# A third probability buffer in attention, and the recurrence's preparation between the output gate's projections

### Which function is being tuned?

```python
def sink_softmax(s, sink):
    m = jnp.maximum(jnp.max(s, axis=-1, keepdims=True), sink)
    p = jnp.exp(s - m)
    return p / (jnp.sum(p, axis=-1, keepdims=True) + jnp.exp(sink - m))
...
    s = jnp.einsum('bcqhgd,bckhd->bchgqk', q_r, kb)
    s = s - slopes * dist[:, None, None]
    p = sink_softmax(s, sink)
    o_r = jnp.einsum('bchgqk,bckhd->bcqhgd', p, vb)
```

```python
    q_dec = q_c * jnp.exp(b_cum)
    k_inv = k_c * jnp.exp(-b_cum)
    k_end = k_c * jnp.exp(b_last - b_cum)
    a = jnp.where(causal, jnp.einsum('bnchd,bnshd->bnhcs', q_dec, k_inv), 0.0)
    o_intra = jnp.einsum('bnhcs,bnshv->bnchv', a, v_c)
    def step(state, inp):
        q_n, k_n, v_n, dec_n = inp
        o_n = jnp.einsum('bchd,bhdv->bchv', q_n, state)
        state = dec_n[..., None] * state + jnp.einsum('bchd,bchv->bhdv', k_n, v_n)
        return state, o_n
...
    o = o * norm_g * jax.nn.silu(r)      # r: a projection of the input, the output gate
```

### What was edited?

Two edits that have nothing to do with each other.

First, `prob` gets three buffers, each of rows of 208 columns where they had 256. The index of `prob` is n % 3 everywhere (front, exponentials, back, transposes), the statistics stay at two buffers. `front(n)` waits for the transposes of step n - 3, and `front(2)` for none.

```diff
+PROBS = 3
-        prob_at = take(2 * GQ * 256)
-        prob = prob_at.rearrange("p (b j n) -> p b j n", b=2, j=GQ)
+        prob_at = take(PROBS * GQ * (P + SIDE))
+        prob = prob_at.rearrange("p (b j n) -> p b j n", b=PROBS, j=GQ)
...
-                if n >= 2:
-
-                    dve.wait_ge(tp_full, tp_at[("p", n - 2)] + 1)
+                if n >= PROBS:
+
+                    dve.wait_ge(tp_full, tp_at[("p", n - PROBS)] + 1)
```

Second, the preparation of the recurrence is put between the five gate projections on TensorE, and between the five Silus and gains on ScalarE and VectorE. No instruction is added or taken away. On TensorE:

```diff
-            for m in range(TILES + 1):
-                g_project(m + 11, m % 4, U_GR + 4 * (m // 4))
-
-            pe.wait_ge(dec_done, GH)
-            for h in range(GH):
-                last = nc.tensor.transpose(bank[0:META, 0, h * P:(h + 1) * P], kinv[:, h, SEQ:L], ident[:])
-            last.then_inc(kt_full, 1)
...
-            g_scores(0)
+            for m in range(TILES + 1):
+                g_project(m + 11, m % 4, U_GR + 4 * (m // 4))
+                if m == 0:
+                    meta_keys()
+                elif m < 3:
+                    meta_state(2 * m - 2)
+                    meta_state(2 * m - 1)
+                elif m == 3:
+                    g_scores(0)
```

`meta_keys` is the four transposes with their wait, `meta_state(h)` one product of the meta tokens; it waits for the copy to `rbuf`, and from h = 2 on for VectorE's scaling of state h - 2. On ScalarE and VectorE:

```diff
             for m in range(TILES + 1):
                 r_gate(m)
-                if m:
+                if m == 0:
+                    act.wait_ge(kt_full, 1)
+                    nc.scalar.activation(rbuf[0:META, 0:GH * P], bank[0:META, 0, :], ACT.Copy).then_inc(ktok_done, 1)
+                else:
                     store_r(m - 1)
+                if m == TILES - 1:
+                    k_tokens(0)
...
+            keys_to_end(0)
+            r_norm(0)
+            for m in range(1, 3):
+                r_norm(m)
+                first_state(2 * m - 2)
+                first_state(2 * m - 1)
+            r_norm(3)
             causal_scores(0)
             keys_to_end(1)
+            r_norm(4)
+            for u in range(U_GO, U_GO + 4):
+                split_lo(u)
```

More of the change, by code:

```diff
@@ L139, in build_trunk @@
         vside = take(TILES * 256).rearrange("p (t n) -> p t n", t=TILES)
-        dist = take(TILES * 256).rearrange("p (t n) -> p t n", t=TILES)
-        prob_at = take(2 * GQ * 256)
-        prob = prob_at.rearrange("p (b j n) -> p b j n", b=2, j=GQ)
+        dist = take(TILES * (P + SIDE)).rearrange("p (t n) -> p t n", t=TILES)
+        prob_at = take(PROBS * GQ * (P + SIDE))
+        prob = prob_at.rearrange("p (b j n) -> p b j n", b=PROBS, j=GQ)
         tpose = take(KD * P).rearrange("p (k n) -> p k n", k=KD)
@@ L1243, in r_gate @@
                 nc.scalar.activation(r_piece(m), bank[:, 6 + (m + 1) % 2, :], ACT.Silu).then_inc(gv_out, 1)
-            for m in range(TILES + 1):
-                r_gate(m)
-                if m:
-                    store_r(m - 1)
-            for u in range(U_GO, U_GO + 4):
-                split_hi(u)
-            act.wait_ge(kt_full, 1)
-            nc.scalar.activation(rbuf[0:META, 0:GH * P], bank[0:META, 0, :], ACT.Copy).then_inc(ktok_done, 1)
             def k_tokens(n):
@@ L1273, in store_h3 @@
                 act.dma_start(h3_d[cols(t), :], zrow[:, t % 2, :]).then_inc(h_stored[t % 2], 16)
-            k_tokens(0)
             for n in range(GM):
@@ L1426, in front @@
                     slope = 2.0 ** (-8.0 * (head(g, j) + 1) / NH)
-                    last = nc.vector.scalar_tensor_tensor(out=prob[:R, b, j, 0:W], in0=dist[:R, dt, 0:W],
+                    last = nc.vector.scalar_tensor_tensor(out=prob[:R, n % PROBS, j, 0:W], in0=dist[:R, dt, 0:W],
                                                           scalar=-slope, in1=ps_s[:R, j, 0:W], op0=ALU.mult,
@@ L1431, in front @@
                 dve.wait_ge(s_read, n + 1)
-                mark(nc.vector.tensor_reduce(st[:, 0:4], prob[:R, b, :, 0:W], X, ALU.max))
+                mark(nc.vector.tensor_reduce(st[:, 0:4], prob[:R, n % PROBS, :, 0:W], X, ALU.max))
                 settle()
@@ L1450, in back @@
                 for j in range(GQ):
-                    last = nc.vector.tensor_scalar(prob[:R, b, j, 0:W], prob[:R, b, j, 0:W], st[:, 4 + j:5 + j],
+                    last = nc.vector.tensor_scalar(prob[:R, n % PROBS, j, 0:W], prob[:R, n % PROBS, j, 0:W], st[:, 4 + j:5 + j],
                                                    None, ALU.mult)
@@ L1889, in r_norm @@
                                         ALU.mult).then_inc(r_ready, 1)
-            for m in range(TILES + 1):
-                r_norm(m)
-            for u in range(U_GO, U_GO + 4):
-                split_lo(u)
             def keys_to_end(n):
@@ L2130, in p_transpose @@
                         w = min(P, width(t) - P * b)
-                        last = nc.tensor.transpose(ps_t[:w, 2 * j + b, 0:R], prob[:R, n % 2, j, P * b:P * b + w],
+                        last = nc.tensor.transpose(ps_t[:w, 2 * j + b, 0:R], prob[:R, n % PROBS, j, P * b:P * b + w],
                                                    ident[:R, :R])
@@ L2452, in _, with meta_keys, meta_state @@
                     last.then_inc(qk_full, 1)
-            for m in range(TILES + 1):
-                g_project(m + 11, m % 4, U_GR + 4 * (m // 4))
-            pe.wait_ge(dec_done, GH)
-            for h in range(GH):
-                last = nc.tensor.transpose(bank[0:META, 0, h * P:(h + 1) * P], kinv[:, h, SEQ:L], ident[:])
-            last.then_inc(kt_full, 1)
-            pe.wait_ge(ktok_done, 1)
-            for h in range(GH):
+            def meta_keys():
+                pe.wait_ge(dec_done, GH)
+                for h in range(GH):
+                    last = nc.tensor.transpose(bank[0:META, 0, h * P:(h + 1) * P], kinv[:, h, SEQ:L], ident[:])
+                last.then_inc(kt_full, 1)
+            def meta_state(h):
+                pe.wait_ge(ktok_done, 1)
                 if h >= 2:
```

8 lines of the change are left out of this document (5 added, 3 removed).

### Where does the old version spend its time?

How to read it: one execution, slowest core, us unless ns; L and a number is a source line. 1 busy time by engine, 2 the same in 40 slices (tenths; PEclk the granted TensorE clock), 3 DMA queues, 4 the chain that set the end, 5 groups by cost and what they waited for, 6 DMA issues and landing times.

```text
span 963.8 us, 14653 instructions
## 1 busy us (share of the span) xinstructions
PE 861.9 (89%) x5242; PEld 723.3 (75%) x5242; DVE 646.7 (67%) x1192; ACT 510.0 (53%) x786; POOL 153.8 (16%) x158
## 2 busy tenths in 40 slices
PE   5999799898879999997899999799888799999994
PEld 4999677676768777775788998588777688777762
DVE  5425776763849888888874552436558488888837
ACT  5323545554438888884124752225225288888820
POOL 1500002111411322220000000001222313232100
PEclk7999799989899999998999999799899999999998
DMA  9922100001658999998514421316025679999842
GB/s 282 252 89 88 44 2 26 22 24 45 205 185 284 376 361 364 367 361 314 168 50 137 152 88 66 109 44 214 27 88 171 237 242 369 372 366 356 333 184 98
DMA packets 75523, 182.21 MB, mean 189 GB/s; under 512 B 11584, under 2 KB 31248, under 8 KB 75456
## 3 DMA queue, kind: packets, MB, share of 16 engines
q1 hardware_dynamic: 57440, 136.40, 40.8%
q0 software_dynamic: 13824, 32.04, 9.4%
q10 hardware_dynamic: 4192, 12.91, 3.5%
HBM read 170.42 MB, written 27.39 MB: 205 GB/s over the span
## 4 chain that ended last, share of the span: by engine, by line
PE 54%; DMA 19%; DVE 18%; issue 5%; ACT 4%; ACTq 0%; SPq 0%; DVEq 0%; POOL 0%; POOLq 0%
DMA w_raw<-in_moe_w_gate_dram 15%; PE bank L2044 13%; PE bank L2046 13%; PE bank L2045 13%; DVE w_lo L1577 3%; PE bank L2131 2%; DVE w_lo L1346 1%; ACT xT_hi L1075 1%; DMA arena<-r_d 1%; DVE zrow L1502 1%; PE bank L2242 1%; PE bank L2173 1%; DVE ln_st L1493 1%; DMA arena<-h_d,idx 1%; ACT w_hi L1062 1%
## 5 line engine op out<-in xcount | busy, mean ns | idle before, releaser
L2044 PE MATMUL bank<-w_hi,xT_hi 128*128 128x512 f32 (+1 forms) x712 | 287.7, 404 | 8.4 <-DVE xT_lo L1741 3.8
L2046 PE MATMUL bank<-w_lo,xT_hi 128*128 128x512 f32 (+1 forms) x712 | 276.9, 389 | 0.0
L2045 PE MATMUL bank<-w_hi,xT_lo 128*128 128x512 f32 (+1 forms) x712 | 276.5, 388 | 0.0
L1577 DVE TENSOR_TENSOR w_lo<-w_raw,w_hi 128x1024 fp32r<-128x1024 f32 x182 | 216.8, 1221 | 8.3 <-ACT w_hi L1062 7.9
L1062 ACT ACTIVATE w_hi<-w_raw 128x1024 fp32r<-128x1024 f32 x182 | 189.8, 1060 | 31.0 <-DMA w_raw<-in_moe_w_gate_dram 15.5
L2044 PEld LDWEIGHTS bank<-w_hi,xT_hi 128*128 128x128 f32 x712 | 136.7, 192 | 36.0 <-DVE xT_lo L1741 4.3
L2046 PEld LDWEIGHTS bank<-w_lo,xT_hi 128*128 128x128 f32 x712 | 135.9, 191 | 28.8
L2045 PEld LDWEIGHTS bank<-w_hi,xT_lo 128*128 128x128 f32 x712 | 136.5, 192 | 24.2
L1346 DVE TENSOR_TENSOR w_lo<-w_raw,w_hi 128x1024 fp32r<-128x1024 f32 x64 | 81.5, 1317 | 58.0 <-ACT w_hi L959 58.0
L2044 PE MATMUL bank<-xT_hi,w_hi 128*128 128x264 f32 x304 | 88.8, 292 | 3.2 <-DVE xT_lo L1352 2.5
L2046 PE MATMUL bank<-xT_lo,w_hi 128*128 128x264 f32 x304 | 88.3, 291 | 0.0
(11 more groups left out here) (287 smaller groups left out, 1160.9 us busy)
## 6 DMA issues: line engine op xcount, KB each, us to landing
w_raw<-in_moe_w_gate_dram SPq DMA_DIRECT2D x64, 512.0 KB, 10.0
w_raw<-in_moe_w_up_dram SPq DMA_DIRECT2D x64, 512.0 KB, 10.2
w_raw<-in_moe_w_down_dram SPq DMA_DIRECT2D x64, 512.0 KB, 9.1
w_raw<-in_gla_w_in_dram SPq DMA_DIRECT2D x24, 512.0 KB, 7.4
arena<-y_d SPq DMA_DIRECT2D x16, 512.0 KB, 7.0
w_raw<-in_attn_w_in_dram SPq DMA_DIRECT2D x12, 512.0 KB, 7.4
h_d<-zrow ACTq DMA_DIRECT2D x10, 512.0 KB, 2.8
w_raw<-in_attn_w_out_dram SPq DMA_DIRECT2D x8, 512.0 KB, 9.3
```

The costliest lines, as they stand in the source:

```text
L1577: nc.vector.tensor_tensor(split_unit(w_lo, u), raw_unit(u), split_unit(w_hi, u).bitcast(F32), ALU.subtract).then_inc(lo_done, 1)
L2044: nc.tensor.matmul(acc, a_hi, b_hi, start=first, stop=False)
L2045: nc.tensor.matmul(acc, a_lo, b_hi, start=False, stop=False)
L2046: return nc.tensor.matmul(acc, a_hi, b_lo, start=False, stop=last)
```

### How fast was the old version?

| | us |
|---|---|
| median of 3 runs (966.69 to 970.64) | 969.16 |
| the profiled execution | 965.53 |
| its span | 963.8 |
| TensorE busy in the span | 861.9 (89%) |
| VectorE busy | 646.7 (67%) |
| ScalarE busy | 510.0 (53%) |
| GpSimd busy | 153.8 (16%) |

### What did the forecast say?

The prediction took TensorE's 14.02 us between dense work at the recurrence start, partly at half clock, as the bound; 10.8 + 1.8 + 1.3 = 13.9 us gave 955.3 us against the 969.16 median, range 950.5 to 960.5.

### Did it help?

Run time went down by 1.7%.

The changed kernel takes **950.95 us** (median of 4 runs, 950.12 to 952.35) against 968.06 us for the kernel before, measured beside it (4 runs, 966.69 to 970.64). The ratio is 0.9833, interval 0.9813 to 0.9853, so 16 us or 1.7% faster (the medians lie 17.1 us apart). The forecast was 955.3 us with a range of 950.5 to 960.5: the sign and the order of size are as forecast, and the gain is 2 to 3 us larger than the 13.9 of the sum.

A forecast was written before the change was run, and what follows sets the result against it.

The forecast's parts named there:

- The gap, 10.8 us: Recurrence start: first step begins at 614.4 instead of 625.24 once its small pieces run between the projections; 10.8 us.
- the first step's clock, 1.8 us: First recurrence step: without idle before it, takes 3.57 us at high clock instead of 5.41; 1.8 us, lower end 0.
- the 12 that the prediction named as its sign: Second recurrence step (g_step 1): sign of being right was a start some 12 to 14 us earlier than 636.22.
- Sum 3.2 us: TensorE's time for the pieces between projections: transposes 0.5, state products 1.7, first scores 1.0; sum 3.2 us.
- Nothing new waits: First projection to second recurrence step: no TensorE wait over 0.5 us; VectorE's work for the second step covered by 0.4 us.
- The `r_d` wait stays: VectorE's 4.87 us stop for r_d stays, because its chain of stores and loads moves as a whole.
- given back on the way: Rival: the r_d load beside expert loads lands relatively later; costs up to 5 us, about 960 us; chance 0.08.
- The third buffer, 1.3 us: Attention's first steps: VectorE's softmax fronts start earlier, so step 4's transposes come 1.3 us sooner; bounds 0 and 3.9.
- PE's 12.6 by only about 2: Attention: sign that TensorE's total wait for VectorE, 12.6 us, is cut by only about 2 us.
- From there PE is end to end: Attention behind the transposes of 110.26: TensorE then runs without gaps, so the gain was put at 1.3 us.
- the 2.6 us of room at its lower end: Attention steps 9, 13, 17: put at 0 by the VectorE-GpSimd port rule; by rows alone up to 2.6 us larger.
- Slower by the clock of thin pieces: Rival: small pieces between projections lower TensorE's clock, up to 5.44 us per projection behind them; 972 to 977 us; chance 0.04.

The follow-up runs named there:

- copy_first: Kernel before, with ScalarE's copy of the meta keys moved ahead of its four weight splits; 968.30 us, ratio 1.0002.
- dve_late: Changed kernel, with two of VectorE's four splits behind the last normalisation made twice; 951.47 us, ratio 0.9830 to the kernel before.
- weave_alone: Changed kernel with the old two probability buffers, so only the recurrence's small pieces placed between the projections remain; 956.08 us, ratio 0.9875 to the kernel before.
- filler: Kernel before, with 80 matmuls on constants behind the meta keys' transposes, in TensorE's 4.50 us wait; 967.39 us, ratio 0.9983.
- scores_after: Changed kernel, with the first scores and their helper work moved back behind all five projections; 951.74 us, ratio 0.9818 to the kernel before.
- order_only: Kernel before, ScalarE's meta-key copy ahead of its splits and VectorE's splits behind the first chunk's preparation, TensorE unchanged; 962.01 us, ratio 0.9934.
- fill_attn: Changed kernel, with 28 to 34 matmuls on constants ahead of the transposes of attention steps 3, 4, 8, 12, 16; 947.60 us, ratio 0.9795 to before.
- fill_both: Kernel fill_attn, with 68 more matmuls on constants ahead of TensorE's wait for the second tile's gate; 944.52 us, ratio 0.9754 to the kernel before.

### Why was the prediction right, and where it missed?

- **The bound** was read rightly, with one limit: TensorE's first wait names ScalarE's copy, but copy_first shows that this wait alone was worth nothing that can be measured (1.0002, 0.9984 to 1.0019). The working counted all the idle from 611.22 to 625.24 and not the 4.50 us, and that is why its sum holds.
- **The gap, 10.8 us, and the first step's clock, 1.8 us.** 11.7 in the trace for 12.6, 12.1 (9.8 to 14.5) in the time: just under the 12 that the prediction named as its sign. The 1.8 held. The mis-sized term is "Sum 3.2 us" for the woven pieces; they cost 4.1. Four products between projections take 1.06 us (588.37 to 589.43) where the working gave 0.86, the transposes 0.35 and not 0.5, and what the working put at nothing: each projection behind a piece takes 0.12 to 0.23 us longer than the 5.44, 0.7 in sum.
- **Nothing new waits** between the first projection and the second step: right, row by row. The slack was 0.8 us for a forecast 0.4, and dve_late (0.9) agrees.
- **The `r_d` wait stays**: 4.08 us before the transposes of the second tile, 4.13 after. The time of weave_alone, 12.1 us for 11.7 in its stretch, shows no sign of "given back on the way".
- **The third buffer, 1.3 us.** This is the step that failed in size. Its mechanism holds for the first steps (step 4's transposes 1.5 us earlier, the waits behind a norm unchanged, VectorE held by GpSimd as before), but the buffer alone saves 4.1 us (2.2 to 5.9), and the sign "PE's 12.6 by only about 2" did not come (12.3). "From there PE is end to end" priced the work behind step 4 at one speed. It started in half clock, and with the clock the first steps give 1.8 us; 0.7 came at steps 10, 14 and 18, which I had put at 0; and for the other 1.6 no cause is shown, since the full clock at steps 11 to 12 comes with two buffers too (copy_first). That 950.95 lies inside the range, by half a microsecond, is partly luck: the 2.6 us of room at its lower end were for steps 9, 13 and 17, which gave a quarter of that.
- **Slower by the clock of thin pieces**: did not come. The clock is 1.00 from 582 to 626 us with the four woven pieces in it. The section "A second HAM failure mode: psum-queue depth-cycling" of the Trainium skill (TensorE: Matmul & The Clock Gate) speaks of idles between the groups; here there were none, so this trace doesn't put that rule to the test.
- **The level.** Of the 4.4 us between 955.3 and 950.95, 1.1 is the reference (968.06 when measured again, 969.16 at the forecast), some 2.8 the buffer, less 0.5 for the weave (12.1 for 12.6), and the rest, about 1, is within the spread of the medians.

### What carries over to other kernels?

Where an engine idles in front of a chain of short dependent steps, the wait that the profile names first need not be worth anything: count from the last dense work (the last long run of full-size matmuls) to the next dense work, and look at what each helper has queued ahead of its part. First put the chain's pieces ahead of the helpers' bulk work (about half of the gain here, for moving a few lines), then weave them between pieces of dense work long enough to cover each round trip (the other half). Price work behind a gap at the clock that its rows show, and work that moves out of such a stretch twice, at both speeds.

### What did the runs show of the hardware?

- Filling one gap of several didn't keep TensorE's clock: after 4.6 us of filler it still fell from 1.00 to 0.66 and 0.50, with waits of 1.29, 0.67 and 1.39 us left. A single wait of 1.57 us (scores_after) or 1.59 us (dve_late) between dense work left it at 1.00. With the single wait at the gate, 4.1 us, filled, it stayed at 1.00 as well.
- The same code meets the clock differently from run to run. Step 0 of attention starts between 91.3 and 92.8 us. Before, filler, order_only and copy_first run the same attention; from step 11 to 12 the first three take 9.9 us and copy_first 8.26, with the clock from 160 to 164 us at 0.65 in before and at 1.00 in copy_first. A difference of 1 to 3 us between two single traces is no evidence; a stretch at full clock repeats to 0.01 us (the 35.03 us of after in weave_alone, fill_attn and fill_both too).
- A table load of 1.28 us stands in front of the first Silu. It was there before the change too, but the weave puts the meta keys' copy right behind it, which the working did not count; the copy still ends 3.4 us before it is wanted.
